# State-space stage in another order, down products in column groups of 32, stage-end norms on three engines

## The edit

Six things change. In the state-space stage the turns of the GLA output use banks 4 to 7, the products by dt (`xs_by_dt`) stand behind the taps of cd8, and the first exponentials of the decays stand ahead of the convolution of cd8. The down products of the last quad put token halves together, in column groups of 32, and are evicted by two copies of 64 rows in place of four of 32. ScalarE normalises the second 512 columns of each token half at both stage ends. In the last layer Pool multiplies and adds the norm's gain and bias there. The first unit of the second layer waits for its turned input in two parts. `ssd_d` is loaded as rows of 16 values and picked apart by two VectorE copies.

```diff
-        pair_job("yturn1_0")
-        pair_job("yturn1_1")
...
+        job("yturn1_0", 4, 5)
+        job("yturn1_1", 6, 7)
...
-            (ssd_d[0:SSD_HD, :], a["ssd_d"][:, 0::2].to_broadcast([SSD_HD, KC])),
-            (ssd_d[SSD_HD:, :], a["ssd_d"][:, 1::2].to_broadcast([SSD_HD, KC])),
+            (ssd_d[:, :], a["ssd_d"].to_broadcast([P, SSD_HEADS])),
...
+            pool.wait_ge(ln_in, 128)
+            for t in range(TB):
+                half = h[:, t, 512:1024]
+                wait_stored(pool, "ffn1", 5 + 2 * t)
+                nc.gpsimd.tensor_tensor(half, half, lnp[:, 0, 512:1024], ALU.mult).then_inc(half_scaled, 1)
+                pool.wait_ge(half_scaled, t + 1)
+                nc.gpsimd.tensor_tensor(half, half, lnp[:, 1, 512:1024], ALU.add).then_inc(rest_ready, 1)
...
+                def by_halves(b, k, wt, cols):
+                    for z in range(TB):
+                        for e in range(2):
+                            g = 2 * z + e
+                            last = mm(bank[b][SLOTS * g:SLOTS * (g + 1), :],
+                                      hid_t[:, k, SLOTS * (2 * e + z):SLOTS * (2 * e + z + 1)], wt(e)[:, cols],
+                                      k == 0, k == FF // P - 1)
+                    return last
...
-                            for e in range(2):
...
-                                last = mm(bank[2 + q][e * 2 * SLOTS:(e + 1) * 2 * SLOTS, :], cols(k, e),
-                                          unit[:, k, q * 512:(q + 1) * 512], k == 0, k == FF // P - 1)
+                            last = by_halves(2 + q, k, unit, slice(q * 512, (q + 1) * 512))
...
+            def turned_half(k):
+                if k % 4 == 0:
+                    for t in range(TB):
+                        wait_stored(pe, f"ffn_turn{t}", list(plan[f"ffn_turn{t}"])[k // 4])
+            feature_unit("cd0", unit_no(1, 0), plain, lead=turned_half)
...
-                        for g in range(4):
-                            r = slice(SLOTS * g, SLOTS * (g + 1))
-                            ins = fn(ye[r, (g % 2) ^ pair, 0:512], bank[2][r, :], ACT.Copy)
+                        for r, t in down_rows(i, pair):
+                            ins = fn(ye[r, t, 0:512], bank[2][r, :], ACT.Copy)
...
                 for t in range(TB):
                     root(0, mv[:, :, 1], t)
+                    b = 5 + 2 * t
+                    act.wait_ge(shift_ready, TB * layer + t + 1)
+                    wait_ready(act, f"ffn{layer}", b)
+                    fn(h[:, t, 512:1024], bank[b][:, :], ACT.Identity, scale=rstd[:, t:t + 1],
+                       bias=offset[:, t:t + 1]).then_inc(stored[b], 1)
...
+            ssd_exps(0)
             conv_unit("cd8", 16, cols_cd, ROWS_CD["conv_w"] + 48, ROWS_CD["conv_b"], 8, 16)
-            ssd_exps(0)
...
             ssd_args(0)
             taps("cd8", 16, cols_cd, cw, 16, 8, 16)
+            xs_by_dt()
             ssd_args(1)
...
             def last_norm(t):
-                wait_root()
-                for q in range(2):
...
+                shifted(t)
+                b = 4 + 2 * t
+                V.scalar_tensor_tensor(out=h[:, t, 0:512], in0=bank[b][:, :], scalar=mv[:, t, 0:1],
+                                       in1=lnp[:, 0, 0:512], op0=ALU.subtract, op1=ALU.mult).then_inc(stored[b], 1)
+                wait_stored(dve, "ffn1", b)
+                V.scalar_tensor_tensor(out=h[:, t, 0:512], in0=h[:, t, 0:512], scalar=rstd[:, t:t + 1],
+                                       in1=lnp[:, 1, 0:512], op0=ALU.mult, op1=ALU.add).then_inc(row_ready, 1)
```

More of the change, by code:

```diff
@@ L137, in build @@
         ssd_par = sb("ssd_par", [SSD_HEADS, 2])
-        ssd_d = sb("ssd_d", [P, KC])
+        ssd_d = sb("ssd_d", [P, SSD_HEADS])
+        ssd_dc = sb("ssd_dc", [P, KC])
         prob = sb("prob", [P, 2, CAUSAL])
@@ L146, in build @@
         rec = sb("rec", [P, TB])
+        offset = sb("offset", [P, TB])
         eps = sb("eps", [P, 2])
@@ L203, in slots_of, with down_rows @@
             return x[:, (2 * pair + e) * 2 * SLOTS:(2 * pair + e + 1) * 2 * SLOTS]
+        def down_rows(i, pair):
+            if i == QUADS - 1:
+                return [(slice(2 * SLOTS * z, 2 * SLOTS * (z + 1)), z ^ pair) for z in range(TB)]
+            return [(slice(SLOTS * g, SLOTS * (g + 1)), (g % 2) ^ pair) for g in range(4)]
         def held(x, t, pair):
@@ L252, in build @@
         fix_in = sem("fix_in")
+        shift_ready = sem("shift_ready")
+        half_scaled = sem("half_scaled")
+        rest_ready = sem("rest_ready")
         cum_stored = sem("cum_stored")
@@ L607, in _ @@
                     cols = slice(q * 512, (q + 1) * 512)
-                    sp.wait_ge(row_ready, 2 * b + q + 1)
+                    sp.wait_ge((row_ready, rest_ready)[q], b + 1)
                     sp.dma_start(out[0, b * P:(b + 1) * P, cols], h[:, b, cols]).then_inc(out_done, 16)
@@ L671, in rest_in, with feature_unit @@
                 pe.wait_ge(ring_rest[n % RING], landed(n))
-            def feature_unit(name, n, columns, qs=range(2)):
+            def feature_unit(name, n, columns, qs=range(2), lead=None):
                 unit_in(n)
@@ L683, in feature_unit @@
                                 rest_in(n)
+                            if m == 0 and lead:
+                                lead(k)
                             last = mm(bank[b][:, (m % 2) * SEQ:(m % 2 + 1) * SEQ], columns(w, k, m), hT[:, k, :],
@@ L1026, in weights, with last_down @@
                     return part
-                def last_down(name, cols):
+                def by_halves(b, k, wt, cols):
[6 more added lines that the diff above has]
+                    return last
+                def last_down(name):
                     for q in range(2):
@@ L1033, in last_down @@
                         pe.wait_ge(last_in[k], 32 * (layer + 1))
+                        unit = lambda e: ring[:, (n0 + MOE_UNITS - 2 + e) % RING, :] \
+                            .rearrange("p (k n) -> p k n", k=FF // P)[:, k, :]
                         for q in range(2):
-                            for e in range(2):
-                                n = n0 + MOE_UNITS - 2 + e
-                                unit = ring[:, n % RING, :].rearrange("p (k n) -> p k n", k=FF // P)
-                                last = mm(bank[2 + q][e * 2 * SLOTS:(e + 1) * 2 * SLOTS, :], cols(k, e),
-                                          unit[:, k, q * 512:(q + 1) * 512], k == 0, k == FF // P - 1)
+                            last = by_halves(2 + q, k, unit, slice(q * 512, (q + 1) * 512))
                             if k == FF // P - 1:
@@ L1124, in experts @@
                         if at == PAIRS - 1:
-                            last_down(name, cols)
+                            last_down(name)
+                            continue
+                        if i == QUADS - 1:
+                            wt = [weights(at, 4 + e, FF // P) for e in range(2)]
+                            for q in range(2):
+                                claim(name, 2 + q)
+                                for k in range(FF // P):
+                                    part = [wt[e](k) for e in range(2)]
+                                    last = by_halves(2 + q, k, lambda e: part[e], slice(q * 512, (q + 1) * 512))
+                                last.then_inc(ready[2 + q], 1)
                             continue
@@ L1219, in _ @@
                     last.then_inc(ready[b], 1)
[L1220 to L1224, removed]
+            def turned_half(k):
[3 more added lines that the diff above has]
+            feature_unit("cd0", unit_no(1, 0), plain, lead=turned_half)
+            feature_unit("cd1", unit_no(1, 1), plain)
             column_groups("cd_sum", tail_cd)
@@ L1769, in _ @@
             dve.wait_ge(par_late, 16 * (len(par_list) - PAR_FIRST))
+            step(V.tensor_copy(ssd_dc[0:SSD_HD, :], ssd_d[0:SSD_HD, 0::2]))
+            step(V.tensor_copy(ssd_dc[SSD_HD:, :], ssd_d[SSD_HD:, 1::2]))
             b0 = first_of("gates")
@@ L2066, in pick, with weigh @@
                                            .to_broadcast([P, TB * EXPERTS, SLOTS]), ALU.is_equal)
-                def weigh(e0):
+                def weigh(e0, by_half=False):
                     for t in range(TB):
                         for g in range(4):
-                            e = 2 * ((g % 2) ^ t) + g // 2
+                            e = 2 * ((g // 2) ^ t) + g % 2 if by_half else 2 * ((g % 2) ^ t) + g // 2
                             at = slice(e0 + e, e0 + e + 1) if isinstance(e0, int) else bass.ds(e0 + e, 1)
@@ L2147, in moe @@
                                 pulled(1, t, j)
-                    weigh(4 * i).then_inc(selw_ready, 1)
+                    weigh(4 * i, i == QUADS - 1).then_inc(selw_ready, 1)
                     for pair in range(2):
@@ L2158, in moe @@
                         wait_ready(dve, f"down{layer}_{i}{pair}", 3)
-                        for g in range(4):
```

(30 more changed lines are left out.)

## What the kernel has to compute

```python
for layer in range(DEPTH):                      # 2
    mix = _mixer_ab(h, ...) if layer % 2 == 0 else _mixer_cd(h, ...)
    h = _layernorm(DEEPNORM_ALPHA * h + mix, ln_mix_g[layer], ln_mix_b[layer])
    ffn = _moe(h, w_router, b_router, moe_w_gate[layer], moe_w_up[layer], moe_w_down[layer])
    h = _layernorm(DEEPNORM_ALPHA * h + ffn, ln_ffn_g[layer], ln_ffn_b[layer])
# state-space part of _mixer_cd
xbc = silu(_causal_conv(sxbc, ssd_conv_w, ssd_conv_b)); xs, bm, cm = split(xbc)
dt = softplus(sdt + ssd_dt_bias); a = -exp(ssd_a_log)
y = _ssd(xs_h * dt[..., None], dt * a, bm, cm)
y = (y + ssd_d[:, None] * xs_h) * silu(sz)
# expert e of _moe
y = y + combine[:, e:e + 1] * ((silu(xt @ w_gate[e]) * (xt @ w_up[e])) @ w_down[e])
```

## Where the time went without the edit

| | |
|---|---|
| time, median of 3 | 1045.64 us (1045.46 to 1046.76) |
| the profiled execution's own time | 1050.56 us |
| its span | 1048.8 us |
| TensorE busy | 973.6 us (93%) |
| VectorE, ScalarE, Pool busy | 306.7, 227.9, 6.1 us |
| mean granted TensorE clock | 0.971 of full speed |
| chain that ended last | TensorE 79%, DMA 8%, VectorE 6% |

### One profiled run, no edit

How to read it: one execution, slowest core, us unless ns; L and a number is a source line. 1 busy time by engine, 2 the same in 40 slices (tenths; PEclk the granted TensorE clock), 3 DMA queues, 4 the chain that set the end, 5 groups by cost and what they waited for, 6 DMA issues and landing times.

```text
span 1048.8 us, 9693 instructions
## 1 busy us (share of the span) xinstructions
PE 973.6 (93%) x3828; PEld 526.4 (50%) x3828; DVE 306.7 (29%) x784; ACT 227.9 (22%) x472; POOL 6.1 (1%) x15
## 2 busy tenths in 40 slices
PE   5899999999999999989799999898998999999995
PEld 4744684554543345333285558777545433453331
DVE  4212053321431113111425333264316211131114
ACT  1021233411111121111302433232442111211111
POOL 0000000000000000000000000000000000000000
PEclk9998999999999999999989989999999899999998
DMA  5882342252789999999974324251564799999992
GB/s 168 324 317 97 144 151 98 113 201 80 271 331 397 422 419 421 421 419 418 391 259 139 143 81 161 81 194 47 199 241 162 284 404 422 421 422 420 420 417 114
DMA packets 66569, 278.80 MB, mean 266 GB/s; under 512 B 9612, under 2 KB 10056, under 8 KB 42712
## 3 DMA queue, kind: packets, MB, share of 16 engines
q1 hardware_dynamic: 65048, 271.82, 66.0%
q0 software_dynamic: 1472, 6.31, 1.7%
HBM read 277.04 MB, written 1.06 MB: 265 GB/s over the span
## 4 chain that ended last, share of the span: by engine, by line
PE 79%; DMA 8%; DVE 6%; ACT 2%; SPq 2%; issue 2%; DVEq 0%
PE bank L646 75%; DMA ring<-in_moe_w_up 7%; PE bank L997 2%; SPq L499 2%; DVE feat L1901 1%; DMA ring<-in_w_in_ab 1%; ACT feat L1396 1%; PE bank L1002 1%; PE bank L1328 1%; PE bank L1046 1%; DVE feat L2161 1%; PE bank L739 0%; DVE feat L2152 0%; PE bank L913 0%; DVE h L2186 0%
## 5 line engine op out<-in xcount | busy, mean ns | idle before, releaser
L646 PE MATMUL bank<-ring,hT 128*64 128x512 f32 (+1 forms) x832 | 278.1, 606 | 10.8 <-issue 5.2
L646 PE MATMUL bank<-ring,feat 128*64 128x512 f32 x1024 | 228.1, 597 | 6.9 <-ACT feat L1396 4.1
L646 PEld LDWEIGHTS bank<-ring,hT 128*64 128x64 f32 (+1 forms) x832 | 114.1, 165 | 164.3 <-issue 157.3
L646 PE MATMUL bank<-hT,ring 128*128 128x256 f32 x768 | 176.1, 392 | 6.6 <-DMA ring<-in_w_in_ab 4.2
L646 PEld LDWEIGHTS bank<-hT,ring 128*128 128x128 f32 x768 | 151.7, 199 | 28.9 <-DMA ring<-in_w_in_ab 4.6
L1396 ACT ACTIVATE feat<-bank 32x512 f32<-32x512 f32 (+2 forms) x136 | 65.8, 500 | 395.0 <-PE bank L646 255.5
L646 PEld LDWEIGHTS bank<-ring,feat 128*64 128x64 f32 x1024 | 76.8, 137 | 148.1 <-issue 138.1
L646 PE MATMUL bank<-ring,yT 128*128 128x512 f32 x256 | 112.8, 595 | 0.0
L2161 DVE COPY feat<-bank 32x512 f32<-32x512 f32 x64 | 44.0, 687 | 149.4 <-PE bank L646 148.8
L646 PEld LDWEIGHTS bank<-ring,yT 128*128 128x128 f32 x256 | 47.9, 190 | 55.3 <-issue 55.1
L2152 DVE TENSOR_TENSOR feat<-feat,bank 128x512 f32<-128x512 f32 x16 | 11.0, 688 | 185.5 <-PE bank L646 185.5
(11 more groups left out here) (227 smaller groups left out, 536.6 us busy)
## 6 DMA issues: line engine op xcount, KB each, us to landing
ring<-in_moe_w_up SPq DMA_DIRECT2D x64, 1024.0 KB, 16.6
ring<-in_moe_w_gate SPq DMA_DIRECT2D x56, 1024.0 KB, 14.7
ring<-in_moe_w_down SPq DMA_DIRECT2D x56, 1024.0 KB, 13.2
ring<-in_w_in_ab SPq DMA_DIRECT2D x24, 1024.0 KB, 14.1
ring<-in_w_in_cd SPq DMA_DIRECT2D x24, 1024.0 KB, 10.8
ring<-in_w_out_ab SPq DMA_DIRECT2D x8, 1024.0 KB, 5.9
ring<-in_moe_w_down SPq DMA_DIRECT2D x16, 512.0 KB, 16.9
ring<-in_w_out_cd SPq DMA_DIRECT2D x8, 1024.0 KB, 6.0
```

The source lines that it names most:

```text
L646: return nc.tensor.matmul(o, l, r, start=start, stop=stop)
```

## Forecast, written ahead of the run

The prediction took TensorE to set the time, each step being worth the TensorE idle it removes. Its terms, 8.8 + 2.8 + 1.4 + 0.7 + 2 = 15.7 us, gave 1030 us, range 1026 to 1036.

## On the chip

Faster: a run takes 1.5% less time than it did.

| | before | after |
|---|---|---|
| time, median | 1045.55 us (4 runs) | 1029.73 us (4 runs, 1027.29 to 1030.29) |
| ratio | | 0.985, interval 0.982 to 0.988 |
| profiled execution's own time, span | 1050.56, 1048.8 us | 1027.29, 1025.5 us |
| TensorE busy | 973.6 us | 960.9 us |
| under 512 B, DMA packets | 9612 | 8700 |

The forecast was 1030 us, 1026 to 1036. The medians differ by 15.8 us, the two spans by 23.3, since the profiled execution of before (1050.56 us) was longer than each of its four timed runs (1046.76 us at most) and that of after the shortest of its four.

What follows compares the result with a forecast made beforehand.

Steps and rivals of the forecast that it cites:

- the start: At the kernel's start, loading the state-space scalars in rows removes part of TensorE's 4.2 us wait for w_in_ab: 2 us.
- the state-space stage: Two TensorE idles go, 3.80 us at the GLA output's turns and 5.02 us before the first scores: 8.8 us.
- the evictions: The last experts' evictions fall from four to two, so the last scatters gain 1.4 us per layer: 2.8 us.
- the norms: At layer 0's end VectorE drops one half-width operation per token half, 1.4 us; at the kernel's end two, 0.7 us.
- Column groups of 32: In the last experts' down products, groups of 32 columns cost no more, since four overlap; no time in the sum.
- The slow-down that the forecast feared: Down-product groups run one after another, a step taking 1.76 us not 0.44: 42 us lost, about 1072 us; slower 0.03.

## Afterwards

### Why the prediction was right in the sum and wrong in three of its terms

The time came out at 1029.7 us, as forecast (1030), but the sum of 15.7 us was right by luck: the errors of its terms cancelled. By lengths in the traces the start gave 5.98 us, the state-space stage 6.05, the evictions 2.8 and the norms 0.2, where 2, 8.8, 2.8 and 2.1 were forecast. The main cause of the 15.8 us gained is two things of about equal size: the load of the state-space scalars by rows (with the load by elements put back alone the kernel took 1037.6 us, 7.8 more; with the row load alone the kernel before gained 5.4), and the order of the state-space stage (with the old order put back alone 1037.3 us, 7.5 more). The last down products in groups of 32, with two evictions in place of four, add 2.9 us (1032.7 with groups of 64 and four evictions), and the norms shared out give nothing that can be measured (1027.5 with VectorE alone). The four parts, each put back alone, sum to 7.8 + 7.5 + 2.9 - 2.3 = 15.9 us by the medians; by the ratios to the kernel before on the same chip it is 6.9 + 6.2 + 2.0 - 2.8 = 12.3 of 15.7, and each ratio is known to some 3 us.

- **The start: 2 us forecast, 5.4 to 7.8 measured by the medians. This term failed most.** The forecast put the load between nothing and all of TensorE's wait of 4.2 us for the second unit, and took the middle, as if the wait were the cap. The load by elements, on the queue ahead of the weights, held the rate at 0 GB/s (rounded) from 20 to 28 us; with rows 317 GB/s flow in that stretch. And the cost doesn't end with the wait: with elements put back TensorE waited 6.0 us for the second unit and then took 16.9 us for it, where the first had taken 14.1; the granted clock was 0.50 in the 5 us behind the wait. The Trainium skill says in "DMA: Bandwidth & Descriptors", Rules for kernel authors, that a strided last dimension becomes one descriptor per element and should be made contiguous; the trace agrees, with 912 fewer packets under 512 B where 1024 elements became 128 rows (896 fewer by that count).
- **The state-space stage: 8.8 us forecast, 6.05 measured in the stage, up to 7.5 in the time.** Both waits that were to go went (3.80 us of the turns of the GLA output for their banks, 5.02 us of the first scores for the convolution of cd9), and cd9's convolution ended at 689.2 us, 1.7 ahead of its scores, where the forecast said about 2. What the forecast left out is that moving the products by dt behind cd8's taps (VectorE's part of that unit's convolution) also moves the moment at which the banks of the turned inputs come free: their second half waited 4.12 us for them. With that half moved between the halves of cd9 the wait was gone, the stage 7.0 us shorter and the kernel at 1022.5 us.
- **The clock, left out of every term.** The forecast priced a step at the idle time that it removes. With the new wait gone too, the stage is 13.05 us shorter than before, 8.82 of it the two waits; the other 4.2 us are the same instructions in less time, as the granted clock before was 0.67 from 667 to 672 us and 0.73 from 712 to 717, behind the two waits, and is 1.00 throughout without them. In the change the granted clock was 0.50 in the 5 us after the wait of 4.12 us, and 1.00 in the same work without it. The Trainium skill tells in "TensorE: Matmul & The Clock Gate", Part 1, that an idle array falls back from 2.4 to 1.2 GHz; the 0.50 agrees.
- **The evictions: 2.8 us forecast, 2.9 measured** by the medians and 2.0 by the ratios, and in the traces 1.38 us at the end of layer 0 and 1.39 at the end of the kernel, 2.8 in all. A copy of 64 rows takes as long as one of 32 (0.70 us on VectorE, 0.60 on ScalarE), so half as many take half the time.
- **Column groups of 32: at no cost, as forecast.** 64 instructions take 7.07 us, the 32 of 64 columns took 7.09. The forecast spoke of four different moving streams; the kernel has four groups but two streams, as the token halves of an expert move the same weights, so four different ones were not tried. The slow-down that the forecast feared, with the groups one after another, did not come. Its price, 42 us for 32 steps, counted one layer: the change has 256 instructions of 32 columns, 64 steps of four in the two layers, so by the forecast's own prices it would have been 84 us.
- **The norms: 1.4 + 0.7 us forecast, about 0.2 in the traces.** At layer 0's end 1.3 us were gained, close to the forecast. At the kernel's end 1.1 us were lost where 0.7 were to be gained: Pool, which no row of before priced, takes 1.6 and 1.26 us for its two operations where VectorE's two took 0.70 each, and holds up VectorE besides (below). The Trainium skill, "GPSIMD Engine Reference", 3.1, has Pool 1.96 times slower than VectorE in a two-input addition of 2048 columns; the trace's addition of 512, 1.26 us where a two-input operation of VectorE on as many took 0.69 (one input of it in PSUM), is 1.8 times slower, near that.

Still open: the exact prices, since the intervals reach some 3 us to either side, and which of the three moves in the state-space stage removed which part, since they were put back together. The wait of layer 1's first unit in two parts was put back in no run. With the norms on VectorE alone and that wait in two parts TensorE stood idle for 1.39 us ahead of the unit; in the kernel before with the row load alone, where the wait is one, for 2.10: some 0.7 us at most hang on it in these traces.

### What to carry to other kernels

A load of a few kilobytes by elements costs what stands behind it on its queue, not its own bytes: look for stretches in which a queue with work moves nothing, and load such data by contiguous rows, picking it apart on an engine. When an eviction is moved later, ask which work next claims that bank, and put that work on the far side of something long. Price a wait of TensorE at more than its length, by rows of the same work with and without a wait ahead of it and from more than one trace, and hand a short tail to Pool only when its own rows show it to be quicker.

### What the runs showed of the hardware

- Two loads of 512 elements of 4 bytes each, issued in 1.37 us, held the queue at 0 GB/s, as the profile rounds it, for about 8 us (20 to 28 us of the span), while the weights' transfers behind them had been issued from 21.3 us on. One load of 128 rows of 64 bytes in their place: 317 GB/s in that stretch.
- A wait of TensorE of 4.12 us cost 7.0 us in all: the granted clock was 0.50 over the next 5 us and 0.90 over the 5 after them. Three other kernels with this wait show 0.50 behind it as well.
- The clock doesn't fall behind every such wait in every execution. The waits ahead of layer 1's first two units and of the turns before them are the same (0.80, 1.24 and 1.55 us) in the traces of the change and of the kernel without the new wait; the granted clock behind them was 1.00 in the one and 0.50, then 0.86, in the other, and the units took 27.86 and 30.88 us. So one trace can misprice such a stretch by 3 us.
- Four column groups of 32, each moving 512 columns of float32 (the weights of two experts, each moved by two groups), overlap fully: 64 instructions in 7.07 us, as 32 of 64 columns (7.09). That is 0.44 us for four, as for one instruction of 128 columns (112.8 us for 256).
- Pool can hold VectorE up. The operation on one column that writes the offset took 0.16 us alone and 1.03 us when it began inside Pool's addition (1017.88 to 1019.14); it ended at 1019.16, as Pool did, and it took 1.03 us there in the four other traces that have it. The Trainium skill, "SBUF — State Buffer", SBUF: two separate sides, says that the two share a port pair which the one that starts first holds for its whole instruction, where VectorE's has two inputs in SBUF; these rows agree. Whether VectorE holds Pool up in turn no run shows: Pool's multiplies, begun while VectorE worked, took 1.61 and 1.68 us, its additions 1.26.
